# Three parts of the modulation rows made by TensorE instead of VectorE, in four partition quarters of a bank

**Profile.** How to read it: one execution, slowest core, us unless ns; L and a number is a source line. 1 busy time by engine, 2 the same in 40 slices (tenths; PEclk the granted TensorE clock), 3 DMA queues, 4 the chain that set the end, 5 groups by cost and what they waited for, 6 DMA issues and landing times.

```text
span 2508.4 us, 33025 instructions
## 1 busy us (share of the span) xinstructions
PE 2374.4 (95%) x13939; PEld 2078.2 (83%) x13939; DVE 1976.5 (79%) x2135; ACT 1460.8 (58%) x1679; POOL 219.3 (9%) x271
## 2 busy tenths in 40 slices
PE   5898999899989999999999999998999999899998
PEld 4776998798878888888888888887888997887997
DVE  6857876699669989898989998986667865767875
ACT  3334433467557777677777777774555654445562
POOL 1100111101000000000000000001401211320110
PEclk9987998999989999999999999999999999999999
DMA  9753677444459999999999999985124554223551
GB/s 328 245 189 127 251 282 291 176 170 168 172 193 369 343 371 344 363 350 360 355 361 353 361 355 355 361 343 187 68 101 151 200 191 159 98 77 119 209 211 68
DMA packets 143031, 612.71 MB, mean 244 GB/s; under 512 B 18696, under 2 KB 33370, under 8 KB 121370
## 3 DMA queue, kind: packets, MB, share of 16 engines
q1 hardware_dynamic: 125968, 554.39, 59.7%
q0 software_dynamic: 15824, 55.72, 6.4%
q10 hardware_dynamic: 1082, 0.40, 0.1%
HBM read 609.40 MB, written 1.08 MB: 243 GB/s over the span
## 4 chain that ended last, share of the span: by engine, by line
PE 79%; DVE 12%; ACT 4%; DMA 3%; issue 2%; POOL 1%; SPq 0%; DVEq 0%; ACTq 0%; POOLq 0%
PE ps L132 76%; PE ps L136 3%; DVE macc L153 1%; DVE eb L145 1%; DVE gate L153 1%; DVE ul_ssm_w L145 1%; DMA beside<-in_moe_mod_w 1%; DMA slots<-in_hyb_mod_w 1%; ACT xn L139 1%; DMA beside<-in_dense_mod_w 1%; DVE xn L150 0%; DVE xn L153 0%; DVE ul_in L145 0%; POOL Ci L145 0%; DVE xn L145 0%
## 5 line engine op out<-in xcount | busy, mean ns | idle before, releaser
L145 DVE TENSOR_TENSOR ul_moe_w<-slots,uh_moe_w 128x2048 fp32r<-128x2048 f32 x334 | 761.5, 2289 | 90.4 <-ACT uh_moe_w L139 89.4
L139 ACT ACTIVATE uh_moe_w<-slots 128x2048 fp32r<-128x2048 f32 x334 | 640.0, 1917 | 199.8 <-PE ps L132 167.2
L132 PE MATMUL ps<-uh_moe_w,XGh 128*128 128x512 f32 x896 | 354.4, 396 | 3.1 <-DVE XGl L145 2.1
L132 PE MATMUL ps<-uh_moe_w,XGl 128*128 128x512 f32 x896 | 349.6, 390 | 0.0
L132 PE MATMUL ps<-ul_moe_w,XGh 128*128 128x512 f32 x896 | 349.0, 389 | 0.0
L145 DVE TENSOR_TENSOR ul_ffn<-slots,uh_ffn 128x2048 fp32r<-128x2048 f32 x64 | 145.8, 2291 | 79.3 <-ACT uh_ffn L139 79.3
L132 PE MATMUL ps<-HTf,uh_ffn 128*128 128x256 f32 x704 | 199.4, 283 | 2.0 <-DVE HTlf L145 2.0
L132 PEld LDWEIGHTS ps<-uh_moe_w,XGh 128*128 128x128 f32 x896 | 168.3, 188 | 39.8 <-DVE ul_moe_w L145 3.8
L132 PE MATMUL ps<-HTf,ul_ffn 128*128 128x256 f32 x704 | 199.2, 283 | 0.0
L132 PE MATMUL ps<-HTlf,uh_ffn 128*128 128x256 f32 x704 | 199.2, 283 | 0.0
L132 PEld LDWEIGHTS ps<-uh_moe_w,XGl 128*128 128x128 f32 x896 | 168.2, 188 | 35.9
(11 more groups left out here) (530 smaller groups left out, 5531.6 us busy)
## 6 DMA issues: line engine op xcount, KB each, us to landing
slots<-in_moe_w_gu SPq DMA_DIRECT2D x111, 2048.0 KB, 9.4
slots<-in_moe_w_down SPq DMA_DIRECT2D x56, 2048.0 KB, 9.0
slots<-in_w_up SPq DMA_DIRECT2D x20, 2048.0 KB, 8.0
slots<-in_w_in SPq DMA_DIRECT2D x14, 2048.0 KB, 8.7
slots<-in_dense_w_gu SPq DMA_DIRECT2D x10, 2048.0 KB, 11.1
slots<-in_ssm_w_in SPq DMA_DIRECT2D x10, 2048.0 KB, 8.4
slots<-in_w_down SPq DMA_DIRECT2D x10, 2048.0 KB, 8.3
slots<-in_dense_w_down SPq DMA_DIRECT2D x5, 2048.0 KB, 10.9
```

The costliest lines, as they stand in the source:

```text
L132: return self.e.matmul(o, lhsT, rhs, start=start, stop=stop, skip_group_check=skip) if self.e else DONE
L139: return self.e.activation(o, i, f, **kw) if self.e else DONE
L145: return self.e.tensor_tensor(o, a, b, op) if self.e else DONE
```

**Timings so far.**

| what | value |
|---|---|
| median of 3 runs | 2509.26 us (2507.23 to 2512.62) |
| the profiled execution | 2510.2 us, its span 2508.4 us |
| TensorE busy in the span | 2374.4 us (95%) |
| VectorE busy | 1976.5 us (79%) |
| ScalarE busy | 1460.8 us (58%) |
| GpSimd busy | 219.3 us (9%) |
| share of TensorE in the chain that ended last | 79% |
| share of VectorE in it | 12% |

**Reference program.**

```python
def adaln(c, w, b):
    mod = jax.nn.silu(c) @ w + b            # [1, 1024] @ [1024, 3072]
    shift, scale, gate = jnp.split(mod[:, None, :], 3, axis=-1)
    return shift, scale, gate

def modulate(x, norm_w, shift, scale):
    return rmsnorm(x, norm_w) * (1 + scale) + shift

# per layer: x = x + gate * layer(modulate(x, norm_w, shift, scale))
def swiglu(h, w_gu, w_down):                # the dense layer
    g, u = jnp.split(h @ w_gu, 2, axis=-1)
    return (jax.nn.silu(g) * u) @ w_down
```

**Change tried.** The three parts of the ssm layer's modulation no longer go through VectorE's multiply and add. For each chunk TensorE makes four plain float32 products: the column of silu(c), repeated 32 times, is the weight, and quarter i of the chunk's 1024 columns goes to partitions 32i to 32i+31 of one bank, where the eight chunks are accumulated. VectorE copies the 128x256 result into `macc`. For parts 0 and 1 two transposes turn it, and VectorE picks and adds the columns; for part 2 four products with a repeated column of the identity spread it into the gate. A chunk's buffer is free when TensorE has used it. A part takes one side step more. The dense stage's tiles use seven banks in turn in place of eight, the side jobs the eighth.

```diff
--- before.py
+++ after.py
@@ -438,6 +438,7 @@
             self.next()
 
 
+BY_TENSOR = {("ssm", 0), ("ssm", 1), ("ssm", 2)}
 SIDE = (("hyb", 0, 2, (2,)), ("dense", 1, 2, (0, 1, 2)), ("ssm", 2, 2, (0, 1, 2)), ("moe", 0, 0, (0, 1, 2)))
 GATE_SLOT = {"hyb": 0, "dense": 1, "ssm": 2, "moe": 0}
 
@@ -979,8 +980,10 @@
                 if n + 2 < len(chunks):
                     get(n + 2)
                 yield
-                free[n % 3] = side.v.at((name, n))
+                free[n % 3] = (side.t if (name, part) in BY_TENSOR else side.v).at((name, n))
                 if k == KC - 1:
+                    if (name, part) in BY_TENSOR:
+                        yield
                     if part == 2:
                         e.wait_ge(*free[2])
                         if name == "hyb":
@@ -993,6 +996,65 @@
                     yield
                     me.done.add((name, "rows" if part == 2 else ("cols", part)))
 
+    def gate_done(e, name, slot, halves=(0, 1)):
+
+        for i in halves:
+            ps = c.psum.of(("gate", name, i))
+            g = gates[slot][:, i * 512:(i + 1) * 512]
+            e.wait_ge(*side.t.at(("gate", name, i)))
+            e.wait_ge(*bias_landed[name].at("bias"))
+            e.tensor_tensor(g, g, ps.t[:, :], ALU.add).then_inc(*side.v.up(("gate", name)))
+            c.psum.leave(("gate", name, i), side.v)
+        return side.t.at(("gate", name, 1))
+
+    def spread_done(e, name, part):
+
+        s1, s2 = s12[name]
+        s_ = (s1 if part else s2)[:, :].rearrange("p (b a) -> p b a", a=2)
+        ps = c.psum.of(("mod", name, part))
+        e.wait_ge(*side.t.at(("mod", name, part)))
+        e.wait_ge(*S.v.at(("cols", "m")))
+        e.tensor_tensor(s_, ps.t[:, 0:256].rearrange("p (a b q) -> p b a q", a=2, q=32)[:, :, :, 0],
+                        vec[name + "_mod_b"][:, part * 8:part * 8 + 8].rearrange("p (b a) -> p b a", a=2), ALU.add).then_inc(*side.v.up(("mod", name, part)))
+        c.psum.leave(("mod", name, part), side.v)
+        if part:
+            e.wait_ge(*side.v.now())
+            e.scalar_tensor_tensor(s1[:, :], s1[:, :], 1.0, vec[name + "_norm"], ALU.add, ALU.mult).then_inc(*side.v.up(("mod", name, "cols")))
+        return side.t.at(("mod", name, part))
+
+    def spread_tensor(e, name, part, k, n, x):
+
+        if k == 0:
+            ps = c.side_banks.take(("spread", name, part))
+            e.wait_ge(*ps.was)
+        ps = c.psum.of(("spread", name, part))
+        e.wait_ge(*S.v.at("sc"))
+        e.wait_ge(*beside_landed[n % 3].at((name, n)))
+        for i in range(4):
+            m = e.matmul(ps.t[32 * i:32 * i + 32, 0:256], sc[:, k:k + 1].to_broadcast([128, 32]), x[:, 256 * i:256 * (i + 1)], k == 0, k == KC - 1)
+        m.then_inc(*side.t.up((name, n)))
+
+    def spread_turned_tensor(e, name, part):
+
+        ps = c.side_banks.take(("mod", name, part))
+        e.wait_ge(*ps.was)
+        e.wait_ge(*ident_landed.at("ident"))
+        e.wait_ge(*side.v.at(("spread", name, part)))
+        for a in range(2):
+            m = e.transpose(ps.t[:, a * 128:(a + 1) * 128], macc[:, a * 128:(a + 1) * 128], K["ident"])
+        m.then_inc(*side.t.up(("mod", name, part)))
+
+    def spread_row_tensor(e, name, part, i):
+
+        ps = c.side_banks.take(("gate", name, i))
+        e.wait_ge(*ps.was)
+        e.wait_ge(*ident_landed.at("ident"))
+        e.wait_ge(*side.v.at(("spread", name, part)))
+        for b in range(2):
+            r = 32 * (2 * i + b)
+            m = e.matmul(ps.t[:, b * 256:(b + 1) * 256], K["ident"][:, r:r + 1].to_broadcast([128, 128]), macc[:, 0:256])
+        m.then_inc(*side.t.up(("gate", name, i)))
+
     def side_vector(e, me):
         last = NOTHING
         for name, slot, bufs, chunks in jobs():
@@ -1000,6 +1062,25 @@
             yield
             for n, (part, k) in enumerate(chunks):
                 yield
+                if (name, part) in BY_TENSOR:
+                    if k < KC - 1:
+                        continue
+                    yield
+                    ps = c.psum.of(("spread", name, part))
+                    e.wait_ge(*side.t.at((name, n)))
+                    e.wait_ge(*last)
+                    e.tensor_copy(macc[:, 0:256], ps.t[:, 0:256]).then_inc(*side.v.up(("spread", name, part)))
+                    c.psum.leave(("spread", name, part), side.v)
+                    for _ in range(2):
+                        yield
+                    if part < 2:
+                        last = spread_done(e, name, part)
+                    else:
+                        gate_done(e, name, slot, (0,))
+                        yield
+                        last = gate_done(e, name, slot, (1,))
+                    me.done.add((name, "rows" if part == 2 else ("cols", part)))
+                    continue
                 e.wait_ge(*beside_landed[n % 3].at((name, n)))
                 if k == 0:
                     e.wait_ge(*last)
@@ -1018,14 +1099,7 @@
                     last = side.t.at(("mod", name, part))
                     me.done.add((name, ("cols", part)))
                     continue
-                for i in range(2):
-                    ps = c.psum.of(("gate", name, i))
-                    g = gates[slot][:, i * 512:(i + 1) * 512]
-                    e.wait_ge(*side.t.at(("gate", name, i)))
-                    e.wait_ge(*bias_landed[name].at("bias"))
-                    e.tensor_tensor(g, g, ps.t[:, :], ALU.add).then_inc(*side.v.up(("gate", name)))
-                    c.psum.leave(("gate", name, i), side.v)
-                last = side.t.at(("gate", name, 1))
+                last = gate_done(e, name, slot)
                 me.done.add((name, "rows"))
 
     def side_tensor(e, me):
@@ -1034,6 +1108,21 @@
             yield
             for n, (part, k) in enumerate(chunks):
                 yield
+                if (name, part) in BY_TENSOR:
+                    spread_tensor(e, name, part, k, n, bufs[n % 3])
+                    if k < KC - 1:
+                        continue
+                    for _ in range(2):
+                        yield
+                    if part < 2:
+                        spread_turned_tensor(e, name, part)
+                    else:
+                        spread_row_tensor(e, name, part, 0)
+                        yield
+                        spread_row_tensor(e, name, part, 1)
+                    yield
+                    me.done.add((name, "rows" if part == 2 else ("cols", part)))
+                    continue
                 if k < KC - 1:
                     continue
                 if part == 2:
@@ -2009,6 +2098,7 @@
     hT, hTl_ = c.put(24.5, "HT1", [128, KC, T], R32), c.put(32.5, "HTl1", [128, KC, T], R32)
     sg = [c.put(40.5 + i, f"sg{i}", [128, T]) for i in range(2)]
     hTh, hTl = c.put(42.5, "hTh", [128, 22, T], R32), c.put(64.5, "hTl", [128, 22, T], R32)
+    bd, bside = c.pool(range(7)), c.pool([7])
     units = pair_units("dense", FF)
     NU = len(units)
     U = Units(S, "w", units + down_units("dense", 22), 2048, buffers=[c.put(at, f"u{n}_dense_w", [128, 3, 2048], R32) for n, at in (("h", 86.5), ("l", 110.5))])
@@ -2027,14 +2117,15 @@
         c.side_t.until(("dense", ("cols", 0)), ("dense", ("cols", 1)))
         turn_tensor(c, e, S, xn, [v.at(("xn", 0)), v.at(("xn", 1))], (6, 5))
         c.side_t.pace = (1, 1)
+        c.side_banks = bside
         for n in range(NU):
             for f in range(2):
                 c.side_t.step()
-                ps = c.banks.take(("dense", n, f))
+                ps = bd.take(("dense", n, f))
                 e.wait_ge(*ps.was)
                 U.columns(e, n, hT, hTl_, ps.t[:, 0:256], f * 128, ready=lambda k: v.at(("HT", 4 + k // 2)), idle=0 if n or f else 6).then_inc(*t.up(("tile", n, f)))
             U.used(n)
-        project_tensor(c, e, S, U, hTh, hTl, NU, [[2 * k, 2 * k + 1] for k in range(11)], lambda k: v.at(("hTl", k)))
+        project_tensor(c, e, S, U, hTh, hTl, NU, [[2 * k, 2 * k + 1] for k in range(11)], lambda k: v.at(("hTl", k)), [[0, 1], [2, 3]])
         c.side_t.until(("dense", "rows"))
         S.t.mark("end")
```

**Effect.** Run time went up by 1.2%.

The changed kernel takes 2541.96 us (median of 4 runs, 2537.69 to 2544.56), the kernel before 2510.94 us beside it: ratio 1.0122, 95% interval 1.0101 to 1.0143, so 31 us slower. 2526 us was forecast.

The account below looks back on a forecast made before the run. TensorE was taken to bound the dense stage's gate and up tiles. Chunk products 28, column sums -5, stage end -3, transfer waits +2 gave 22, minus at most 5 for better overlap: about 17 us slower, 2526 us, range 2506 to 2546.

Parts of the forecast that it names:

- the stretch is TensorE's: Dense stage, gate and up tiles: TensorE busy 127.40 of 128.67 us, so VectorE time saved buys almost nothing, added TensorE time is paid in full.
- the chunk products: Gate and up tiles: 24 chunks of four quarter products, five halves left of eight per chunk, 28 us added, held likeliest.
- The overlapping case: Chunk products in the gate and up tiles: all four quarters overlap, two halves' time left, 11 us plus 3 for layout change.
- the 3 for entering and leaving the quarters: Chunk products on TensorE: changing the array's layout, estimated at 3 us on top of the 11 us for overlapping quarters.
- The forecast for full overlap: Whole change if all four quarters overlap: 11 + 3 - 5 - 3 + 2 = 8 us slower.
- I count 3 us back: Dense stage's end: one more side step per part moves the last job behind the stage, saving 3 us of VectorE and TensorE waits.
- a term too large: The chunk products in the gate and up tiles, 28 us added on TensorE.
- one of the wrong sign: The 3 us counted back at the dense stage's end from one more side step per part.
- The strongest way to a faster kernel: Full overlap without switching cost, no late transfer, all 12 us of tail waits back: -6 us, 2503 us; faster given 0.13.
- The wait of TensorE for a chunk's transfer: Dense stage: TensorE now waits itself for each chunk's transfer, perhaps 2 us added.

**Why the prediction was wrong.**

The change took 31 us, and 17 were forecast. By the runs about 9.5 us of the 31 are the exchange of VectorE's passes for TensorE's products, about 9.5 the single PSUM bank of the side jobs, and about 12 the one side step more per part.

**Right: the stretch is TensorE's.** It was argued that from 259 to 388 us TensorE is busy 99% of the time at the full granted clock, so that VectorE's time is worth nothing there and TensorE's is paid in full. With two side banks and the old number of side steps, so that only the exchange was left, VectorE was 26.1 us less busy in the gate and up stretch (106.33 to 80.25 us) and the stretch grew by 12.2 us. With the chunk products issued twice in that kernel it grew by another 12.6 us.

**Too high: the chunk products.** 28 us were taken, on the assumption that a quarter's second half holds up the next quarter's first. All four quarters overlap, first halves within 20 ns of each other and second halves 0.24 us later; a chunk costs 0.77 us, 24 of them 18 us. The overlapping case had been worked out as 11 + 3; the 3 for entering and leaving the quarters, for which there was no row, is 8 (0.34 us a chunk). The kernel with only the exchange left takes 2521.57 us, ratio 1.0038, 9.5 us slower than before. The forecast for full overlap was 8, and that the two lie so near is partly luck: in its profile 3.8 us come back in the down projection through a higher granted clock (0.95 against 0.90), which no term of the sum held.

**The step that failed: "I count 3 us back" at the end of the stage, and no term for the single side bank.** The sum gave the fitting of the side jobs around the products -3 us; it measured about +21 by the runs. The division of the banks, seven for the tiles and one for the side jobs, stood in the diff and was priced at nothing. A gate row is made in two halves of one bank each. With one bank the second half can't start until VectorE has added the first, and VectorE works in program order: at the ssm gate it stood behind the splitting of the next weights, for which it waited 6.0 us, at the moe gate behind the residual additions. TensorE waited 4.9 us for the first addition and 6.95 us for the second, 11.9 us where the kernel before had none of it. The mean granted clock fell with these pauses, to 0.83 from 375 to 395 us and to 0.61 from 490 to 508 us (the kernel before had 1.00 from 375 to 395 us and 0.90 at the entry). With two side banks and six for the tiles, nothing else changed, the time fell from ratio 1.0122 to 1.0084, 9.5 us; with the old steps the second bank is worth 9 us (1.0074 to 1.0038); and the division of the banks alone, with VectorE still making every part, made the kernel before 12.6 us slower (2524.1 us, ratio 1.0050).

**The steps.** The 3 us back were to come from two waits at the end of the stage, 6.4 us of VectorE for the moe gate's bias and 5.5 us of TensorE for the sums. One more side step per part did take the first out of the stage, but that bought nothing that could be measured: the same three steps put into the kernel before took it out too, TensorE's waits for the sums grew from 6.8 to 10.0 us (255 us to the end of the entry), and the time stayed (ratio 0.9996, 0.9983 to 1.0009). In the changed kernel the steps cost 12 us: taken back, they gave 12 us with one bank (1.0122 to 1.0074) and 11.6 us with two (1.0084 to 1.0038). They put VectorE's last three passes, each behind its transfer, ahead of the residual additions, and the moe gate's row behind the projection: the entry of the ssm stage took 26.5 us in place of 14.4. Put into the kernel before they lengthened the entry too, by 5.5 us, and the stage and the entry by 4.3 us in the profile. What makes them dearer in the changed kernel stays open. The edit that takes them back there also makes VectorE copy a finished part a step earlier, which the steps put in alone don't contain; with the later copy TensorE waited 1.8 us for each of two copies, with the earlier one never. No run separates the two.

**The sum as measured.** Over the kernel before, in us; the profile's column is the dense stage and the entry of one execution each:

| kernel | by the runs | in the profile |
|---|---|---|
| products, two side banks, old steps | 9.5 | 8.4 |
| products, one side bank, old steps | 18.6 | 11.1 |
| products, two side banks, one step more | 21.1 | 16.4 |
| products, one side bank, one step more (the change) | 30.6 | 30.2 |
| no products, one side bank | 12.6 | 10.4 |
| no products, one step more | -1.0 | 4.3 |

By the runs the bank costs 9 to 9.5 us and the steps 11.6 to 12, whichever is put in first. By the profiles it depends on the order: the bank 2.7 us with the old steps and 13.8 with the new, the steps 8.0 with two banks and 19.1 with one. These are single executions, and what follows the stage differs between them by up to 8.6 us, so how far bank and steps raise each other's price is not settled. Either way about a third of the 31 us is the price of the products and two thirds are how the side jobs were fitted around them. The forecast of 17 us came from a term too large, one of the wrong sign and one left out, and the first hid part of the others: that the measured time is no more than 16 us above the 2526 us is luck.

**The other side.** The strongest way to a faster kernel, full overlap without a switching cost and all 12 us of the waits at the end given back, wanted three things. The overlap came true, but not without a switching cost (8 us), and the waits were not given back: half of them were VectorE's, and TensorE got waits for a bank in their place. The wait of TensorE for a chunk's transfer, for which 2 us were set, did not come at all.

By the Trainium skill, "TensorE: Matmul & The Clock Gate", in the part on packing small matmuls, products that go to different 32-partition groups of the output run concurrently. The 20 ns between the first starts of four quarters agree.

In its section on the measured speedup that page of the Trainium skill gives about 4 ns of issue for each such tile. By the recorded starts it is 7 ns here. The 0.34 us once per chunk for entering and leaving are the larger share at this size.

**What to carry to other kernels.**

Where one engine is the limit at 99% and the full clock, work given to it is paid in full, however idle the engine it comes from becomes: price the exchange by the limiting engine's rows alone. A wait of the other engine is no time to be won as long as the limiting engine does not stand behind it. When banks are divided between a main line and a side line, look for every place where the side line takes two banks in a row; with one bank the producer stands still until the consumer, in its own program order, has reached the first. Count also the pause's clock, and ask where each additional step puts the last piece of side work: three steps cost nothing in one kernel here and 12 us in its neighbour.

**What the runs showed of the hardware.**

- Four plain float32 products of 256 columns into four partition quarters, with weights of 32 columns, run together: eight recorded halves in 0.64 us, sixteen in 1.07 us. Two halves of four quarters cost 0.43 us of TensorE's time, as much as two halves of one full-width product of 256 columns (0.215 us apart, with two side banks and the old steps).
- Going from full products to quarters and back cost 0.34 us each time (0.77 us of a chunk less 0.43 for its two halves), 8 us in all, more than four tenths of the price of the chunks.
- Pauses of TensorE of 5 to 7 us were followed by a stretch at the lower of its two clock levels, 1.2 GHz. Behind the 4.92 us pause the granted clock was 0.50 from 388.65 to 394.36 us, and the tile's products began 0.21 us apart in place of 0.12. Behind the 6.95 us pause the 24 records of identity products at the entry, 2.84 us in the kernel before, took 4.67 us.
